# Moving a depthwise convolution and its LayerNorm into the input-projection pipeline

### What does this kernel compute?

```python
n = rms_norm(h, mix_norm_g)
z = n @ w_in
a, gate, c_q, c_kv, k_r = jnp.split(z, [512, 1024, 1408, 1664], axis=-1)
u = a * jax.nn.sigmoid(gate)
u = causal_depthwise_conv(u, conv_w, conv_b)            # 31 taps, 512 channels
u = jax.nn.silu(layer_norm(u, conv_ln_g, conv_ln_b))
...                                                     # latent attention -> o
mix = jnp.concatenate([rms_norm(u, conv_out_g), rms_norm(o, attn_out_g)], axis=-1)
h = h + mix @ w_out
...                                                     # gated MLP with a 3-tap convolution
```

### What was edited?

The convolution's second stage and the barrier before it are gone. `conv_units` adds its work to the first stage's pipe as units behind the gate units of each group, in halves of 256 tokens: four convolution units, one for the statistics, four that apply the norm. Convolutions alternate between the two PSUM banks of the gates, statistics use the two banks of the projections. To make room, the input tile has two buffers instead of three, and an unused table is no longer loaded. The input weights arrive in eight pieces cut by columns and halves of the rows instead of by rows. At a barrier, every engine but TensorE now also waits for its own last operations.

```diff
@@ barrier
-                if v and self.seen[e].get(k, 0) < v and not (k == e):
+                if v and self.seen[e].get(k, 0) < v and not (k == e and e == "pe"):
@@ first stage
-        xts = [sb1("xt%d" % i, [128, D]) for i in range(3)]
+        xts = [sb1("xt%d" % i, [128, D]) for i in range(2)]
...
+        CT = 256
...
-        for kc in range(8):
-            load_cast(win[:, kc, :], win_d.ap()[:, kc, :], B_win)
+        for (ca, cb_) in ((1408, 1696), (1024, 1408), (0, 512), (512, 1024)):
+            for k0 in range(0, 8, 4):
+                load_cast(win[:, k0:k0 + 4, ca:cb_], win_d.ap()[:, k0:k0 + 4, ca:cb_], B_win)
...
+        def conv_units(c0, n):
+            wt = wtile(c0)
+            wts = sorted(set([max(0, wtile(max(0, c0 - 30))), wt]))
+            for i in range(4):
...
+                    def c0_():
+                        bank = ag_r.next()[i % 2]
+                        st["b"] = bank
+                        P.op("pe", mm_group(ps[:, bank, 0:n], [(diag[:, i, k, :], uT[:, i, c0 + k:c0 + k + n]) for k in range(31)]),
+                             [B_diag, B_upad] + [B_uT[t] for t in wts], [B_ps[bank]])
+
+                    def c1_():
...
+                        P.op("act", act(y_sb[:, i, 0:n], ps[:, bank, 0:n], AF.Identity, bias=cb), [B_ps[bank]] + CONST, [B_y[i]])
+                        P.op("dve", cp(ybf[:, i, 0:n], y_sb[:, i, 0:n]), [B_y[i]], [B_ybf])
+                        P.op("act", act(ysq[:, i, 0:n], y_sb[:, i, 0:n], AF.Square), [B_y[i]], [B_ysq])
+                    pipe1.unit([None, None, None, None, c0_, c1_])
...
+            def t0_():
+                bm = lt_r.next()
+                bq = lt_r.next()
+                sst["b"] = (bm, bq)
...
+            def t1_():
...
+            def t2_():
...
+            def t3_():
+                P.op("act", act(m2, m2, AF.Sqrt), [B_stat], [B_stat])
+
+            def t4_():
+                P.op("dve", lambda e: e.reciprocal(rs, m2), [B_stat], [B_stat])
+            pipe1.unit([None] * 5 + [t0_, t1_, t2_, t3_, t4_])
+            for i in range(4):
...
+                    def p0_():
...
+                        P.op("dve", tt(t[:, 0:n], y_sb[:, i, 0:n], mean, ALU.subtract), [B_y[i], B_stat], [tb_])
+                        P.op("dve", tt(t[:, 0:n], t[:, 0:n], rs, ALU.mult), [tb_, B_stat], [tb_])
+
+                    def p1_():
...
+                        P.op("act", act(swT[:, i, c0:c0 + n], t[:, 0:n], AF.Silu, bias=lb, scale=lg), [tb_] + CONST, [B_swT[wt]])
+                    pipe1.unit([None] * 9 + [p0_, p1_])
...
@@ end of process_group, for own groups and the halo
+                if stop >= 2:
+                    for cs in range(0, ntok, CT):
+                        conv_units(wcol + cs, min(CT, ntok - cs))
@@ between the stages
-        P.barrier()
-        A.lo = mark1
...
-        cv_r = Rot([0, 1, 2, 3])
-        for (c0, n) in ([(0, HALO)] + [(HALO + g * 512, 512) for g in range(4)] if stop >= 2 else []):
...
```

More of the change, by code:

```diff
@@ L334, in build @@
         csk = sb1("csk", [128, 33, 32])
-        csq = sb1("csq", [128, 17, 32])
-        xts = [sb1("xt%d" % i, [128, D]) for i in range(3)]
+        xts = [sb1("xt%d" % i, [128, D]) for i in range(2)]
         junk = sb1("junk", [128, D], BF)
@@ L343, in build @@
         sig_sb = [sb1("sig%d" % i, [128, 512]) for i in range(2)]
+        CT = 256
+        y_sb = sb1("y_sb", [128, 4, CT])
+        ybf = sb1("ybf", [128, 4, CT], BF)
+        ysq = sb1("ysq", [128, 4, CT], BF)
+        stat = sb1("stat", [128, 3, CT])
+        tmp2 = [sb1("tmp2_%d" % i, [128, CT]) for i in range(2)]
+        B_y = [Buf() for _ in range(4)]
+        B_ybf = Buf()
+        B_ysq = Buf()
+        B_stat = Buf()
+        tmp_r = Rot([(tmp2[i], Buf()) for i in range(2)])
         B_win = Buf()
-        for kc in range(8):
-            load_cast(win[:, kc, :], win_d.ap()[:, kc, :], B_win)
+        for (ca, cb_) in ((1408, 1696), (1024, 1408), (0, 512), (512, 1024)):
+            for k0 in range(0, 8, 4):
+                load_cast(win[:, k0:k0 + 4, ca:cb_], win_d.ap()[:, k0:k0 + 4, ca:cb_], B_win)
         for kc in range(3):
@@ L357, in build @@
         P.dma("sp", dmaf(csk[:], csk_d.ap()), [], [B_g])
-        P.dma("sp", dmaf(csq[:], csq_d.ap()), [], [B_g])
         B_uT = [Buf() for _ in range(5)]
@@ L369, in diag_unit @@
             return f
-        xt_r = Rot([(xts[i], Buf()) for i in range(3)])
+        xt_r = Rot([(xts[i], Buf()) for i in range(2)])
         nb_r = Rot([(nbs[i], Buf()) for i in range(2)])
@@ L418, in rope_T, with mkc, mka @@
             P.op("dve", tt(out_bf[:, :, 16:32], t[2], t[3], ALU.add), [B_rtmp], [out_buf])
+        def conv_units(c0, n):
+            wt = wtile(c0)
+            wts = sorted(set([max(0, wtile(max(0, c0 - 30))), wt]))
+            for i in range(4):
+                def mkc(i=i):
+                    st = {}
+                    def c0_():
[4 more added lines that the diff above has]
+                    def c1_():
+                        bank = st["b"]
+                        cb = vecs[:, V_CB + i:V_CB + i + 1]
+                        P.op("act", act(y_sb[:, i, 0:n], ps[:, bank, 0:n], AF.Identity, bias=cb), [B_ps[bank]] + CONST, [B_y[i]])
+                        P.op("dve", cp(ybf[:, i, 0:n], y_sb[:, i, 0:n]), [B_y[i]], [B_ybf])
+                        P.op("act", act(ysq[:, i, 0:n], y_sb[:, i, 0:n], AF.Square), [B_y[i]], [B_ysq])
+                    pipe1.unit([None, None, None, None, c0_, c1_])
+                mkc()
+            mean = stat[:, 0, 0:n]
+            m2 = stat[:, 1, 0:n]
+            rs = stat[:, 2, 0:n]
+            sst = {}
+            def t0_():
+                bm = lt_r.next()
+                bq = lt_r.next()
+                sst["b"] = (bm, bq)
+                P.op("pe", mm_group(ps[:, bm, 0:n], [(onesm[:], ybf[:, i, 0:n]) for i in range(4)]), [B_ybf, B_c2], [B_ps[bm]])
+                P.op("pe", mm_group(ps[:, bq, 0:n], [(onesm[:], ysq[:, i, 0:n]) for i in range(4)]), [B_ysq, B_c2], [B_ps[bq]])
+            def t1_():
+                bm, bq = sst["b"]
+                P.op("act", act(mean, ps[:, bm, 0:n], AF.Copy), [B_ps[bm]], [B_stat])
+                P.op("act", act(m2, ps[:, bm, 0:n], AF.Square), [B_ps[bm]], [B_stat])
+                P.op("act", act(rs, ps[:, bq, 0:n], AF.Copy), [B_ps[bq]], [B_stat])
+            def t2_():
+                P.op("dve", tt(m2, rs, m2, ALU.subtract), [B_stat], [B_stat])
+                P.op("dve", ts(m2, m2, EPS, None, ALU.add), [B_stat], [B_stat])
+            def t3_():
[4 more added lines that the diff above has]
+            for i in range(4):
+                def mka(i=i):
+                    st = {}
+                    def p0_():
+                        t, tb_ = tmp_r.next()
+                        st["t"] = (t, tb_)
+                        P.op("dve", tt(t[:, 0:n], y_sb[:, i, 0:n], mean, ALU.subtract), [B_y[i], B_stat], [tb_])
+                        P.op("dve", tt(t[:, 0:n], t[:, 0:n], rs, ALU.mult), [tb_, B_stat], [tb_])
+                    def p1_():
+                        t, tb_ = st["t"]
+                        lg = vecs[:, V_LG + i:V_LG + i + 1]
+                        lb = vecs[:, V_LB + i:V_LB + i + 1]
+                        P.op("act", act(swT[:, i, c0:c0 + n], t[:, 0:n], AF.Silu, bias=lb, scale=lg), [tb_] + CONST, [B_swT[wt]])
+                    pipe1.unit([None] * 9 + [p0_, p1_])
+                mka()
```

### What did one profiled run look like?

One profiled execution on the slowest core, in us unless ns is written; L12 is line 12 of the kernel. 1 busy time (PEld: TensorE's weight loads), 2 busy tenths in 40 slices (PEclk: granted clock), 3 DMA queues, 4 the chain that ended last, 5 costly groups with the idle time before them and its releaser, 6 DMA issues.

```text
span 2146.3 us, 26813 instructions; the slowest of 8 cores (2130.1 to 2146.3 us)
## 1 busy us (share of the span) xinstructions
PE 1551.1 (72%) x7810; PEld 694.0 (32%) x7810; DVE 940.6 (44%) x1874; ACT 1009.0 (47%) x1762; POOL 104.7 (5%) x149
## 2 busy tenths in 40 slices
PE   0445666699655888888878887577795887858885
PEld 0222333344122222222223232244342443324432
DVE  2563322223355332232332322468625786258852
ACT  1444444233533657657657576355312563126531
POOL 1000000000000000000000000311101000100000
PEclk9756788799877989889889899889998999989998
DMA  6311110000210000000000000357412452125511
GB/s 151 87 53 60 40 40 10 1 1 1 70 49 1 1 0 1 1 1 1 1 1 1 0 1 11 92 96 128 72 47 78 71 91 37 69 57 89 89 30 43
DMA packets 28265, 89.68 MB, mean 42 GB/s; under 512 B 3334, under 2 KB 4614, under 8 KB 27914
## 3 DMA queue, kind: packets, MB, share of 16 engines
q0 software_dynamic: 14832, 44.96, 12.8%
q1 hardware_dynamic: 13292, 43.01, 6.1%
HBM read 124.00 MB, written 8.39 MB: 62 GB/s over the span
## 4 chain that ended last, share of the span: by engine, by line
PE 45%; DVE 21%; ACT 13%; issue 12%; DMA 6%; DVEq 1%; POOL 1%; ACTq 0%; SPq 0%; POOLq 0%
PE ps L291 29%; PE ps L810 8%; DVE acc L278 8%; PE ps L792 7%; ACT PT L801 6%; DMA win<-win 2%; DVE rden L826 2%; DVE h L278 2%; ACT acc L267 2%; DVE rt L270 1%; ACT sg L267 1%; ACT junk L266 1%; DMA wst<-wout 1%; DVE diag L274 1%; DMA xt<-xw 1%
## 5 line engine op out<-in xcount | busy, mean ns | idle before, releaser
L801 ACT ACTIVATE PT<-ps 128x1024 bf16<-128x1024 f32 (+7 forms) x584 | 425.3, 770 | 213.0 <-PE ps L792 151.1
L291 PE MATMUL ps<-nT,wup 128*128 128x512 bf16 (+2 forms) x2112 | 332.6, 315 | 70.4 <-DVE acc L278 28.5
L810 PE MATMUL ps<-PT,Vt 128*65 128x512 bf16 (+5 forms) x1000 | 283.8, 354 | 50.4 <-ACT PT L801 41.8
L278 DVE SCALAR_TENSOR_TENSOR acc<-ps,vecs,acc 128x510 f32<-128x510 f32 (+2 forms) x528 | 290.2, 570 | 47.7 <-ACT acc L267 20.0
L792 PE MATMUL ps<-QT,KT 97*128 97x512 bf16 (+7 forms) x1000 | 287.5, 366 | 2.0 <-DVE KT L281 2.0
L291 PEld LDWEIGHTS ps<-nT,wup 128*128 128x128 bf16 x2112 | 183.5, 99 | 219.2 <-issue 100.8
L267 ACT ACTIVATE acc<-ps,vecs 128x510 f32<-128x510 f32 (+2 forms) x264 | 167.8, 637 | 115.4 <-DVE actT L270 51.6
L291 PE MATMUL ps<-wdn,actT 128*128 128x512 bf16 (+2 forms) x792 | 179.2, 390 | 24.5 <-DVE actT L270 24.5
L810 PEld LDWEIGHTS ps<-PT,Vt 128*65 128x65 bf16 (+1 forms) x1000 | 84.2, 113 | 258.7 <-issue 254.8
L266 ACT ACTIVATE junk<-h 128x1024 bf16<-128x1024 f32 (+2 forms) x36 | 38.0, 1057 | 237.1 <-DVE h L270 159.7
L291 PE MATMUL ps<-win,nT 128*128 128x288 bf16 (+3 forms) x400 | 102.1, 436 | 60.3 <-DVE rtmp L270 38.0
(11 more groups left out here) (99 smaller groups left out, 1436.4 us busy)
## 6 DMA issues: line engine op xcount, KB each, us to landing
wup<-wup POOLq DMA_DIRECT2D x66, 512.0 KB, 5.9
xt<-xw SPq DMA_DIRECT2D x31, 512.0 KB
xt<-xp SPq DMA_DIRECT2D x16, 512.0 KB
wdn<-wdn POOLq DMA_DIRECT2D x22, 256.0 KB, 5.7
out<-outs SPq DMA_DIRECT2D x9, 512.0 KB
wst<-wout SPq DMA_DIRECT2D x16, 256.0 KB
win<-win POOLq DMA_DIRECT2D x8, 424.0 KB, 6.6
out<-outs SPq DMA_DIRECT2D x6, 504.0 KB
```

Source lines behind the costliest of these rows:

```text
L278: return lambda e: e.scalar_tensor_tensor(out, in0, scalar, in1, op0, op1)
L291: ins = e.matmul(out, l, r, start=(i == 0), stop=(i == n - 1))
L801: P.op("act", lambda e: e.activation(pt[:nk, 0:gs, qo:nq], ps[:nk, b0:b0 + gs, qo:nq], AF.Exp, scale=SCALE), [B_ps[b] for b in banks[:gs]] ...
L810: ins = e.matmul(ps[0:65, OB, qo_:nq], Vt[:nk_, bi, h, :], pt[:nk_, i, qo_:nq], start=(first and i == 0), stop=(last and i == gs - 1))
```

### What were the times without the change?

| | us |
|---|---|
| median of the measured times (2144.83 to 2151.56) | 2148.19 |
| profiled execution, its own time | 2147.86 |
| its span on the slowest core | 2146.3 |
| TensorE busy | 1551.1 |
| ScalarE busy | 1009.0 |
| VectorE busy | 940.6 |

### What was predicted before the run?

Bound by TensorE's in-order queue and, in the four own-half groups, each block's round trip. Additions of 40 us less 8 removed gave about +32, taken as +27 for partial hiding: 2175 us, range 2142 to 2212.

### What happened to the run time?

The kernel now needs 3.5% more time.

The changed kernel took 2228.69 us (median, 2221.21 to 2261.78 in 11 executions); in the same comparisons the kernel before took 2154.3 us. The ratio is 1.0348, 95% interval 1.032 to 1.0376: slower, by about 75 us. Ratios here compare undisturbed executions alone; the medians hold the others too.

What follows compares the result with a forecast made beforehand.

Steps and rivals of the forecast that it cites:

- the additions: Ahead of attention: table loads, gate waits, later scaling and smaller operations, +40 us in sum; part could hide in ScalarE's waits.
- The convolution only moves in TensorE's queue.: Own-half groups: convolution follows the gates instead of standing between blocks, so roughly 4 x 28.7 us only move, without gain.
- One load or a little more in the chain of twelve blocks, 18 us.: Blocks' chain: second-half Silus alternate with the next group's square roots; loads of 1283 ns add about 18 us.
- The next group's scaling starts only after the statistics, 3 us per group.: Between groups: squares and scaling start after half 2's statistics instead of under the gates; 4 x 3 = 12 us added.
- The halo's chain and the finer weight load, with the narrower operations about 2 us.: Start and halo: more, narrower operations, the halo's chain and finer weight load add about 2 us, uncertain.
- The first convolution waits for its last gate, 8 us.: Each group's first convolution waits for the last gate's multiply, sigmoid and hops; 4 x 2 = 8 us added.
- Two input buffers should suffice, as a block takes over 7 us.: Input loading: two buffers instead of three should suffice because a block takes over 7 us; no cost added.
- Barrier and half of the last LayerNorm's tail go, 8 us.: Before the convolution and at its end: a drain of some 3 us and half the LayerNorm tail go; 8 us removed.

### Why was the prediction wrong?

The forecast was 2175 us (2142 to 2212); measured were 2228.69. That it would be slower, and why no gain would come, was right. Three steps failed: the table loads in the blocks' chain were put at 18 us, and a kernel that leaves out only the LayerNorm's Silu, and with it 41 of 52 loads, was 30 to 40 us faster; the later scaling between two groups was put at 3 us per group, and the way to the next group took 7.6 us more, 4.3 of them by the order alone; and two input buffers were put at nothing and cost 11 to 19 us. Together the additions, 40 us in the forecast, came to about 90 us in the traces (82.0 us of loss and 8 us of removed work).

**The main cause.** LayerNorm work put behind each group stands in the in-order queues of ScalarE and VectorE ahead of and between the operations by which the next group's blocks advance. Moving the convolution and LayerNorm units behind the last group, and nothing else, brought 64 of the 75 us back (ratio to the kernel before 1.0049 instead of 1.0348). That the cost is the LayerNorm's work and not the convolution's matmuls is read from the traces, as no run moved one without the other: the convolution of a group takes 29.7 us behind the gates and 30.5 in its own stage, while the blocks of a group take 9.5 us more with ScalarE busy for 26.95 instead of 13.31 us. The other 11 us fit the third input buffer that was given up: taking it from the kernel before alone cost a ratio of 1.0053, and with the units behind the last group the first own block starts 12.8 us late, ahead of all convolution, after which nothing more is lost (the convolution takes 3.8 us more there, and the shorter end of the last LayerNorm gives 4.6 back).

**"The convolution only moves in TensorE's queue."** Right. In the changed trace the convolution of a group runs densely for 29.77 us between the last gate and the next group's transposes, and the blocks' gaps stay empty. To fill them its matmuls would have to be emitted between the blocks' units; no run tried that.

**"One load or a little more in the chain of twelve blocks, 18 us."** The mechanism was right, the size wrong. The traced block had three loads of 1283 ns and a Silu of 0.60 us between two projections. The first stage went from 28 to 52 loads, and TensorE's waits for the rotary operations from 38.0 to 71.6 us. With Identity in place of Silu, which lasts as long (588 against 594 ns) but left 11 loads of 52, the work ahead of attention was 38.5 us shorter by the median over the cores (41 loads, 52.6 us of ScalarE time, were gone), and the kernel 30 to 40 us faster. The Trainium skill, on the page "ScalarE: Activation LUTs", section "What ACT_TABLE_LOAD costs", puts the load at about 1283 ns, which agrees with the trace, and adds a drain of about 1380 ns to each switch; here a load, a 0.20 us square root and the next load start at 438.38, 439.68 and 439.90, so no such drain stands in this chain, and the measurement decides.

**Is it the number of loads?** Not by itself. With the four Silus of a half emitted together the loads fell to 28, yet the kernel was as slow (ratio 1.0394): 4.0 us of Silus and their load stood ahead of the next group's square sum, and the others made one block 15.1 us long. With the convolution behind the last group there were 36 loads and the ratio was 1.0049. The same page of the Trainium skill, in its section "Rules for kernel authors", advises doing all of one table set before switching; here that cut the loads and saved nothing, as the grouped operations stayed in the chain of the blocks.

**"The next group's scaling starts only after the statistics, 3 us per group."** The mechanism was right, the size too small. Without Silu's table and with three buffers, 10.6 us passed from the end of the convolution to the next projection, where 6.3 us passed before from the end of the last gate: 4.3 us per group for the order alone. In the changed kernel it was 14.0 us, 7.6 more than before, with a DMA wait of 3.92 us in the chain.

**"The halo's chain and the finer weight load, with the narrower operations about 2 us."** Too small. From the halo's projection to the first own block it is 26.0 instead of 16.4 us in the changed kernel, 9.7 us more; with all convolution units behind the last group it is 17.4.

**"The first convolution waits for its last gate, 8 us."** Right: the trace has 7.0 us of such waits of the wide convolutions, and 7.9 with the halo's.

**"Two input buffers should suffice, as a block takes over 7 us."** This step failed. What counts is not the mean distance of blocks but when the buffer comes free. The third block's input can only be issued after the first block's scaling, and ScalarE's queue holds the third block's square sum ahead of the copy that the first block's projection needs; in the changed trace that put a 3.92 us DMA into the chain at the start of the group. ScalarE's waits for inputs, past the very first, were 47.6 us (28.3 and 19.3); with three buffers 9.8 us. The cost was 11 us in the kernel before, and about 19 us in the changed one, whose LayerNorm stands in the way of the first scalings.

**"Barrier and half of the last LayerNorm's tail go, 8 us."** About right: the drain of 3.4 us before the convolution (422.8 to 426.2) is gone, and from the last wide convolution to attention's preparation it is 15 us (637.8 to 652.7) instead of some 20 (551.1 to 570.7). The start, with the weights cut otherwise, came 3.6 us later on the slowest cores, but on those of the runs with the same cut the first projection started anywhere from 56.9 to 60.5 us, against 56.9 before. By the median over the cores it is 56.2 to 60.7 us with the new cut, and 55.1 and 57.3 in the two kernels with the old one. The cut was not tested alone, so a few us may be its.

**What stays open.** Without Silu's table and with three buffers the work ahead of attention is still 21.4 us longer than before. In that kernel's trace the first own block starts 7.1 us later (195.02 against 187.87), and a group takes 99.2 us (391.87 to 491.04) instead of 91.5: 4.3 us of it on the way to the next group, 2.4 between the blocks, 1.7 in the wait for the last gate. Less work at the end gives some of it back. What makes the blocks slower there, perhaps VectorE's normalisations between their rotary operations, was not separated. Two kernels were not built: one with the convolution between the groups and the LayerNorm behind the last one, and one with all units behind the last group and three input buffers.

### What carries over to other kernels?

Idle time of an engine is not room for other work unless that work's place in its queue is where the idle time lies. Before interleaving a stage, write down for each engine which operations will stand between two links of the critical chain, and price those, table loads included; grouping them lowers their number but not what they delay. And when a buffer is given up to make room, check when the one that must be reused comes free in the worst block, not in the mean one.

### What did the runs show of the hardware?

Halving the convolution's width cost TensorE little: 124 matmuls of 256 columns took 13.76 us at the full granted clock (111 ns each), against 28.72 us for 132 of 512 columns (218 ns each) in the kernel before, although every one of them has a weight load that the trace shows as 98 ns. Two table loads can stand 0.2 us apart around one short square root, each at 1283 ns, with no pause behind them.
